# Scores of the stick-breaking attention issued head by head instead of in pairs of heads

### What does this kernel compute?

```python
z = jnp.einsum('bqhd,bshd->bhqs', q_b, k)
log_1m = jnp.where(earlier, jax.nn.log_sigmoid(-z), 0.0)
between = lax.cumsum(log_1m, axis=3, reverse=True) - log_1m
att = jnp.where(earlier, jnp.exp(jax.nn.log_sigmoid(z) + between), 0.0)
return jnp.einsum('bhqs,bshd->bqhd', att.astype(v.dtype), v)
```

### What does the change do?

s0 and s2 go through single heads instead of pairs. In s0 both score matmuls of a head stand together. In s2 each head first waits for GpSimd's mask; then come the scores of the first 128 keys, ntri on their 256 columns, nones, the scores of the second 128 keys, and ntri on their 128 columns. The ntri matmul over 384 columns is so split into one of 256 and one of 128.

```diff
             def s0(g):
-                for p_ in (2 * g, 2 * g + 1):
-                    os = [bank(e, ("sb", "z", hh), ("dve", ("sb", "z", hh))) for hh in (2 * p_, 2 * p_ + 1)]
-                    for a in range(2):
-                        e.matmul(os[a][:, 0:256], k_[half(a), p_, 0:128], q_[half(a), p_, :], start=True, stop=True, skip_group_check=True)
-                    for a in range(2):
-                        e.matmul(os[a][:, 256:384], k_[half(a), p_, 128:256], q_[half(a), p_, 128:256], start=True, stop=True,
-                                 skip_group_check=True).then_inc(*up("mm", ("sb", "z", 2 * p_ + a)))
+                for u in range(G):
+                    hh = g * G + u
+                    rows_, p_ = slice(64 * (hh % 2), 64 * (hh % 2) + 64), hh // 2
+                    o = bank(e, ("sb", "z", hh), ("dve", ("sb", "z", hh)))
+                    e.matmul(o[:, 0:256], k_[rows_, p_, 0:128], q_[rows_, p_, :], start=True, stop=True, skip_group_check=True)
+                    e.matmul(o[:, 256:384], k_[rows_, p_, 128:256], q_[rows_, p_, 128:256], start=True, stop=True,
+                             skip_group_check=True).then_inc(*up("mm", ("sb", "z", hh)))
 
             def s2(g):
-                for p_ in (2 * g, 2 * g + 1):
-                    os = [bank(e, ("sb", "w", hh), ("dve", ("sb", "w", hh))) for hh in (2 * p_, 2 * p_ + 1)]
-                    for a in range(2):
-                        e.matmul(os[a][:, 0:256], k_[half(a), p_, 0:128], q_[half(a), p_, :], start=True, stop=False, skip_group_check=True)
-                    for a in range(2):
-                        e.matmul(os[a][:, 256:384], k_[half(a), p_, 128:256], q_[half(a), p_, 128:256], start=False, stop=False, skip_group_check=True)
-                    for a in range(2):
-                        hh = 2 * p_ + a
-                        x = sp_[g % 2][:, (hh % G) * 384:(hh % G) * 384 + 384]
-                        e.wait_ge(*at("pool", ("sb", "sp", hh)))
-                        e.matmul(os[a][:, 0:384], C("ntri"), x, start=False, stop=False, skip_group_check=True)
-                        e.matmul(os[a][:, 128:256], C("nones"), x[:, 256:384], start=False, stop=True,
-                                 skip_group_check=True).then_inc(*up("mm", ("sb", "w", hh)))
+                for u in range(G):
+                    hh = g * G + u
+                    rows_, p_ = slice(64 * (hh % 2), 64 * (hh % 2) + 64), hh // 2
+                    x = sp_[g % 2][:, u * 384:u * 384 + 384]
+                    o = bank(e, ("sb", "w", hh), ("dve", ("sb", "w", hh)))
+                    e.wait_ge(*at("pool", ("sb", "sp", hh)))
+                    e.matmul(o[:, 0:256], k_[rows_, p_, 0:128], q_[rows_, p_, :], start=True, stop=False, skip_group_check=True)
+                    e.matmul(o[:, 0:256], C("ntri"), x[:, 0:256], start=False, stop=False, skip_group_check=True)
+                    e.matmul(o[:, 128:256], C("nones"), x[:, 256:384], start=False, stop=True, skip_group_check=True)
+                    e.matmul(o[:, 256:384], k_[rows_, p_, 128:256], q_[rows_, p_, 128:256], start=True, stop=False, skip_group_check=True)
+                    e.matmul(o[:, 256:384], C("ntri"), x[:, 256:384], start=False, stop=True,
+                             skip_group_check=True).then_inc(*up("mm", ("sb", "w", hh)))
```

### Where does the old version spend its time?

The page is one execution under the profiler, slowest core; times in us unless marked ns, Lnnn a source line. Parts: engine busy times, 40 slices in busy tenths (PEclk is TensorE's granted clock), DMA queues, the critical chain, the costliest instruction groups (busy, mean ns, idle before and its releaser), DMA issues.

```text
span 1968.9 us, 43310 instructions
## 1 busy us (share of the span) xinstructions
PE 1842.0 (94%) x18607; PEld 1635.5 (83%) x18607; DVE 1297.4 (66%) x1838; ACT 1039.0 (53%) x1571; POOL 167.5 (9%) x122
## 2 busy tenths in 40 slices
PE   6988899999889999899899999987999999998998
PEld 5887698889758888888598888887788888887887
DVE  6875367865565776477667857876267765775764
ACT  5744365554345555354555545744355544565455
POOL 0061100000020000113100000151100000000000
PEclk9999999999989999999899999999989999998999
DMA  6420245556764555445556563320145555443541
GB/s 190 130 81 4 66 153 192 184 183 200 235 207 143 186 193 179 137 155 159 185 152 196 187 195 103 128 78 4 38 140 189 192 187 164 139 141 94 169 132 65
DMA packets 288534, 288.16 MB, mean 146 GB/s; under 512 B 15240, under 2 KB 286328, under 8 KB 288344
## 3 DMA queue, kind: packets, MB, share of 16 engines
q1 hardware_dynamic: 285048, 284.28, 45.3%
q10 hardware_dynamic: 3296, 1.11, 0.3%
HBM read 284.32 MB, written 1.05 MB: 145 GB/s over the span
## 4 chain that ended last, share of the span: by engine, by line
PE 88%; DVE 5%; ACT 3%; issue 3%; DMA 0%; POOL 0%; SPq 0%; DVEq 0%; ACTq 0%; POOLq 0%
PE ps L409 22%; PE ps L410 12%; PE ps L391 10%; PE ps L392 9%; PE ps L393 9%; PE ps L785 3%; PE ps L427 2%; PE ps L426 2%; PE ps L428 2%; PE ps L755 1%; PE ps L683 1%; PE ps L769 1%; PE ps L616 1%; PE ps L698 1%; PE ps L948 1%
## 5 line engine op out<-in xcount | busy, mean ns | idle before, releaser
L453 DVE TENSOR_TENSOR wl<-raw,wh 128x1024 fp32r<-128x1024 f32 x484 | 598.2, 1252 | 323.0 <-ACT wh L443 317.8
L443 ACT ACTIVATE wh<-raw 128x1024 fp32r<-128x1024 f32 x484 | 501.0, 1043 | 432.5 <-PE ps L410 198.9
L409 PE MATMUL ps<-HH,wh 128*128 128x512 f32 x1408 | 489.3, 391 | 0.0
L410 PE MATMUL ps<-HH,wl 128*128 128x256 f32 x1408 | 397.0, 282 | 0.0
L409 PEld LDWEIGHTS ps<-HH,wh 128*128 128x128 f32 x1408 | 264.3, 188 | 55.3
L391 PE MATMUL ps<-HH,wh 128*128 128x256 f32 x928 | 271.3, 292 | 9.9 <-DVE HH L2428 5.5
L410 PEld LDWEIGHTS ps<-HH,wl 128*128 128x128 f32 x1408 | 266.1, 189 | 0.1
L392 PE MATMUL ps<-HH,wh 128*128 128x256 f32 x928 | 263.8, 284 | 0.0
L393 PE MATMUL ps<-HH,wl 128*128 128x256 f32 x928 | 263.5, 284 | 0.0
L391 PEld LDWEIGHTS ps<-HH,wh 128*128 128x128 f32 x928 | 179.2, 193 | 19.9 <-issue 6.6
L391 PE MATMUL ps<-XH,wh 128*128 128x256 f32 x576 | 168.7, 293 | 15.3 <-DVE XH L1982 15.3
(11 more groups left out here) (328 smaller groups left out, 3204.2 us busy)
## 6 DMA issues: line engine op xcount, KB each, us to landing
raw<-in_ffn_w_gu_dram SPq DMA_DIRECT2D x88, 1024.0 KB, 5.1
raw<-in_ffn_w_down_dram SPq DMA_DIRECT2D x32, 1024.0 KB, 5.3
raw<-in_w_in_dram SPq DMA_DIRECT2D x32, 1024.0 KB, 5.5
raw<-in_rw_w_rkv_dram SPq DMA_DIRECT2D x24, 1024.0 KB, 5.5
B<-in_w_ada_dram SPq DMA_DIRECT2D x24, 1024.0 KB, 6.4
raw<-in_ds_w_in_dram SPq DMA_DIRECT2D x14, 1024.0 KB, 5.8
raw<-in_ffn_w_down_dram SPq DMA_DIRECT2D x16, 768.0 KB, 4.7
raw<-in_sb_w_qkv_dram SPq DMA_DIRECT2D x12, 1024.0 KB, 5.2
```

Source lines behind the costliest of these rows:

```text
L409: e.matmul(o[:, m, :], h_[:, k, c], x_, start=k0 + k == 0, stop=False, skip_group_check=True)
L410: i = e.matmul(o[:, m, 0:S], l_[:, k, c], x_[:, 0, :], start=False, stop=k0 + k == kt - 1, skip_group_check=True)
L443: e.activation(wh[:, u % UNITS, 0:kn * 256], raw[:, j % RAW, k0 * 256:(k0 + kn) * 256], ACT.Copy).then_inc(*up("hi"))
L453: e.tensor_tensor(wl[:, u % UNITS, 0:kn * 256], raw[:, j % RAW, k0 * 256:(k0 + kn) * 256], wh[:, u % UNITS, 0:kn * 256].bitcast(F32), ALU. ...
```

### How long did it take before?

| | |
|---|---|
| time, median of 3 runs | 1970.79 us (1968.48 to 1971.91) |
| the profiled execution's own time | 1970.79 us |
| its span | 1968.9 us |
| TensorE matmul busy (PE) | 1842.0 us, 94% |
| TensorE weight load busy (PEld) | 1635.5 us, 83% |
| VectorE (DVE) | 1297.4 us, 66% |
| ScalarE (ACT) | 1039.0 us, 53% |
| GpSimd (POOL) | 167.5 us, 9% |
| chain that ended last | PE 88%, DVE 5%, ACT 3%, issue 3% |
| mean granted TensorE clock | 0.969 |

### Did it help?

The kernel now needs 1.3% more time.

The time went from 1971.35 to 2001.44 us (medians of four runs each), a ratio of 1.013 with a 95% interval of 1.0086 to 1.0174: slower by 17 to 34 us. The executions of the kernel after spread from 1983.88 to 2014.61 us in 31 of them. The four of before stayed between 1968.48 and 1972.08 us, but in a longer series, taken with the later runs, before spread as well (1961.53 to 1976.64 us in 19 executions), so part of the spread is there without the change. The traced execution is one of the faster: its span is 1983.8 us. So its trace holds 15 us of the loss, and the rest has to be looked for in other runs.

What follows compares the result with a forecast made beforehand. No engine is full in the attention stage; TensorE bounds its last three s2 calls. Six pairs at about 1.2 us (7.2 us) plus 0.5 us for the first s2 give +7.7 us, 1978.5 us, 8 in 10 between 1974.0 and 1983.0.

Steps and rivals of the forecast that it cites:

- the stage is bound by TensorE where s2 stands: Attention stage, last three s2 calls: the chain of waits runs through TensorE, so what it does longer, the end shows.
- s0 costs next to nothing: In s0, neighbouring heads overlap even when issued head by head, so the change costs next to nothing there.
- the lost overlap: In s2, a full-height matmul behind every score matmul ends overlap: a pair's scores go from 0.65 to about 1.3 us, +0.65.
- a change between 64 and 128 rows: In s2, eight changes a pair instead of twice: three more return trips at 0.2 to 0.3 us, some 0.6 us.
- the first s2 and the clock: First s2 has slack since ScalarE is busy, but loses the score matmuls that ran before its wait: +0.5 us.
- the clock counted in one direction only: Third s2: busier TensorE keeps the higher clock, gives back about 3 us, ending at 1973 us; chance of same 0.17.

### Why was the prediction wrong?

**The main cause.** The change makes the kernel 1.3% slower (1.0086 to 1.0174) because in s2, where the scores are computed again and ntri and nones added, each pair of heads costs TensorE more at the full clock, and because in the new order s2 didn't get the clock back in any traced call where it had fallen. The direction was forecast; the size was +7.7 us forecast and +30.1 measured. With s2 changed alone the kernel took 1994.81 us against 1970.50; with s0 changed alone 1971.61. On one chip the kernel before took 1967.51 us, the change 1996.29, the change with idle matmuls added ahead of the first s2 and in the third group 1979.75 and the kernel before with the same additions 1970.23. So about 9.5 us are the order itself, and 16.5 us go away when idle matmuls keep the clock up ahead of s2, though they add work and no instruction of s2 changes.

**Right: the stage is bound by TensorE where s2 stands.** From the second s2 to the end of the stage the traces grew by 10.9 us, and six pairs at +1.83 us make 11.0. Behind the stage nothing took it up for certain; a stage of small matmuls some 665 us later was 5 us shorter in that trace, but its length varies by 8 us in traces of all the kernels.

**Right: s0 costs next to nothing.** With s0 changed alone the kernel took 1.0003 of the time of before (0.9985 to 1.0022). Heads of the two halves overlap also when each is issued whole, as the other attention's rows had shown: in the change's trace, a pair of s0 takes 0.75 us at the full clock.

**Right: the lost overlap.** Two heads' scores no longer overlapping in s2 were put at 0.65 us a pair; with both score matmuls of a head together in s2 and no overlap of heads, the pair cost 1.03 us more than before, of which 0.63 us are left after two more changes between 64 and 128 rows at 0.20 us each.

**Mis-sized: a change between 64 and 128 rows.** The prediction put six more of them at 0.6 us a pair, half to all of a price it read off the trace for the return trip. With four of the eight taken away, at the same columns, a pair fell from 4.62 to 3.82 us, so each costs 0.20 us, six cost 1.2 us, and a pair costs 1.83 us more instead of 1.2. The price had been in the trace of the kernel before: its pair took 2.79 us where columns account for 2.4, which is 0.2 for each of its two changes. It was halved without a row that asked for it. The Trainium skill, TensorEngine Tiling (Array Packing), Tiling Modes under "Key Properties", says that changing the tiling mode drains TensorE; the trace agrees that a change has a price, 0.20 us, and doesn't show what the engine does in it. This step alone, 11.0 for 7.2 us, would have ended at about 1982 us, inside the range.

**Failed: the first s2 and the clock.** The prediction gave the first s2 +0.5 us, since ScalarE leaves slack behind it. At the full clock that holds: with the idle matmuls added, the way from the first s0 to the second s2 grew by only 0.8 us against the kernel before with the same additions (29.0 to 29.7 us). But in the change the first s2 ran at 1.2 GHz from end to end, 16.7 us in place of 9.2, and the way to the second s2 grew by 10.0 us. This is the step that missed most. Before, the paired s2 had come out of the lower level within 4 us of its wait, and that was taken over for the new order, though in those 4 us only matmuls of 128 rows had run. The longer wait ahead of it (5.02 us against 4.08) doesn't explain it: in one trace of the change the wait was 4.08 us too, and in variants calls stayed low behind waits of 2.86 and 1.39 us.

**Failed: the clock counted in one direction only.** The prediction let the clock move the time only as a way to a smaller one, with a busier TensorE holding it up. The records are denser and the clock lower: 16.00 of 16.00 us busy at a granted 0.50. In eight calls of s2 in the traces of the new order and its variants the clock was low from the first head's second matmul on at the latest, and in none of them did it come back before the call ended; where a call started low and rose, it rose during its first score matmul, behind matmuls of the unrelated product (pe_ada) at the lower clock. In the order of pairs the first call was low as well, in the kernel before and with s0 alone changed, and there the clock came back within 4 us in both traces. The Trainium skill, TensorE: Matmul & The Clock Gate, Part 1 ("What's actually happening"), says that the throttled clock is the default and that activity releases it. The trace agrees on the two levels, and shows besides that a stretch can be busy by its records and yet not be released.

**What is open.** In the traces of the change itself, of executions of 1984 to 1991 us, only the first s2 ran low, and their stages are about 21 us longer than before. That a second call at the lower clock makes the typical execution of 1996 to 2001 us is argued, not shown for the change: of the 16.5 us that the idle matmuls took off, 7.3 are seen in the traced stages (98.2 and 90.9 us). Low calls elsewhere are shown in variants: the third s2 with idle matmuls ahead of the first one only, the first and the fourth with idle matmuls in the third group only, at 16.1 to 16.6 us a call in place of 9.2. But the latter execution, of 2014.24 us, lies 28.6 us above the first trace of the change with 12.0 us of that in the stage, so other stages take part as well. Nor is it shown which property of the order keeps the clock down: the changes of height, the lost overlap, the half-used array and the place of the scores, which now stand behind the wait, change together. With four changes a pair in place of eight the first s2 stayed low as well, so halving them isn't enough.

### What carries over to other kernels?

Price a new order of matmuls at both clock levels and ask whether it can lift the clock by itself: where the trace shows a rise within a few us of a wait, look which matmuls ran there, as another order may stay at half the speed until something else comes (16.5 us here). Keep matmuls that use half the rows next to one another, since each change between half and full height cost 0.20 us here and a lone half-height matmul gives up its overlap (0.63 us a pair). When the median lies above every traced execution, compare the granted clock stage by stage in several traces, and add idle matmuls ahead of the slow stretch to see whether the loss goes. Then look in the trace whether they sit in the wait or behind it: a matmul that waits for the same buffer as the work behind it doesn't fill the wait.

### What did the runs show that was not expected?

- TensorE stayed at 1.2 GHz through a call of 16.7 us with no gap between its records (16.00 of 16.00 us busy, granted clock 0.50).
- Nine matmuls that compute nothing of use, five in a wait and four behind one, took 16.5 us off the time of the change (nine of ten executions then lay within 3.2 us); in the kernel before they took nothing off.
- With idle matmuls in one place only, other calls were low: ahead of the first s2 alone, the third was; in the third group alone, the first and the fourth (one trace each).
